# First query products among the rotated-key products, key turns behind the first batch, whole-row input: one encoder layer on 8 cores

## The chip, the cores and the metric

The kernel runs on the 8 cores of one Trainium2 chip, the same program on each. Every core computes 32 of the 256 tokens and reads all weights from HBM itself; nothing is exchanged. The metric is the device time of the slowest core in microseconds (us). The "span" is the time from the first to the last instruction of a core in one profiled execution.

## The reference, cut to what matters

`x` is (1, 256, 2048), float32. One layer:

```
h  = LN_emb(x)
[q|k|v] = h @ W_in            12 dilated heads + 4 differential heads, 128 wide
                              (rotary embedding on the first quarter of each head)
h  = LN1(a*h + [heads] @ W_out)
q  = h @ w_query ; scores against 8x2x128 sub-keys ; top 16 of 16x16 per head
h  = LN2(a*h + sum over 128 experts of gate * gelu(u.h) * v)
```

## The kernel before, in words

**Weights as a stream.** All dense weights are cut into tiles of 1 MB (128 partitions x 2048 float32). SyncE (SP) loads them in a fixed order into a ring of 12 slots: tiles 0 to 3 `w_k_rot` (the rotated part of the keys), 4 to 11 `w_q` for the first pair of head groups, 12 to 17 `w_k`, 18 to 25 `w_q` for the second pair, 26 to 31 `w_k`, 32 to 47 `w_v`, 48 to 63 `w_out`, 64 to 79 `w_query`. A tile's load waits until the tile 12 places earlier is used up (`wait_used`, on the counters `k_used` and `w_used`). Behind the ring come 64 indirect gathers of expert rows (`peer_u`, `peer_v`), issued by GpSimd.

**Start (lines 448 to 700, 1040 to 1092).** `x` is loaded in four pieces of 512 columns, each with rows of 2 KB; VectorE takes statistics of a piece when it is in (line 673), aggregates (676), GpSimd computes the root with a power (472), and VectorE normalizes two tiles of 128 columns at a time (`norm_pair`, 686 and 693). Gain and bias of the norm are spread over the partitions by TensorE (1040); ScalarE copies the bias out. TensorE turns the normalized tiles (`turn_h`, 1065); ScalarE copies a high part in the rounded format, VectorE the low part. `rotated_keys(j)` multiplies two tiles per step with three products each for high and low parts (1078 to 1080), into PSUM banks 2 and 3; it needs the high and low weights that ScalarE (514) and VectorE (734) make.

**After the key products.** TensorE does the query products of the first pair, 8 tiles with 16 matmuls each (1097), then turns the queries (1107) and the keys (1128). Meanwhile ScalarE copies the key rows out (535) and VectorE rotates them (`key_rotation`, 699 to 708) and sums the lambda vectors (753). VectorE rotates the queries, copies the turned keys (860), and only then starts the first of five batches.

**A batch.** `weights_of_queries(b)` (1154) multiplies the queries with the rows of `w_k` into four banks; ScalarE and VectorE copy the result (`qw_out`, 566 and 824), TensorE turns it (`turn_weights`, 1032), ScalarE and VectorE write high and low parts (572, 830), and `scores(b)` (1183 to 1192) multiplies them with h. Batches overlap as TensorE's program order says. Batch 0 and 1 use the same three tiles. Then come the softmax, the products of the probabilities with h (1235 to 1237) and the value products (1260), which free one slot each.

**End.** The last normalization (`wide_norm(1)`, lines 921 to 934) takes statistics, adds epsilon (928), scales a first time (931) while GpSimd computes the power (495), scales a second time (934), and SP stores the result (462).

## Time and profile before

| | |
|---|---|
| Median of 3 runs | 500.18 us (499.23 to 500.35) |
| Profiled execution | 496.95 us |
| Span of its slowest core (core 1) | 494.9 us |
| Spans of the 8 cores | 485.1 to 494.9 us |
| Mean granted TensorE clock, core 1 | 0.714 |
| TensorE matmul busy | 303.5 us (61%) |
| VectorE busy | 183.6 us (37%) |
| ScalarE busy | 64.4 us (13%) |
| GpSimd busy | 100.1 us (20%) |
| Moved by DMA | 155.51 MB, mean 314 GB/s |

Busy shares are averages over stages with different limits; the table by stretch and the waits say which engine or transfer sets the end of a stage. GB/s is what the DMA engines of the core moved. The granted clock is the share of TensorE's full speed (2.4 GHz) that was granted.

### The profile page before, as it was taken

What the parts mean: (1) busy time and instruction counts of PE and PEld (TensorE: products, weight loads), DVE (VectorE), ACT (ScalarE), POOL (GpSimd) and SP (SyncE); (2) the same over time, 40 slices, a digit from 0 to 9 for tenths busy, and PEclk for the clock granted to TensorE, in tenths of its full rate; (3) what the DMA queues carried; (4) which work ended last, traced back from release to release, by engine and by line L of the source; (5) the groups of instructions that cost most, each with busy time, mean ns of one, the idle gap of its engine ahead of it and who ended that gap; (6) DMA issues with size and microseconds to landing.
All of it is one profiled execution on the core that took longest, in us unless ns stands there. A gap on an engine that the chain in (4) does not pass through costs nothing.

```text
span 494.9 us, 5865 instructions; the slowest of 8 cores (485.1 to 494.9 us)
## 1 busy us (share of the span) xinstructions
PE 303.5 (61%) x2512; PEld 143.5 (29%) x2512; DVE 183.6 (37%) x359; ACT 64.4 (13%) x151; POOL 100.1 (20%) x76
## 2 busy tenths in 40 slices
PE   7399978998979999994657621100000366665662
PEld 2177623765349777520222300000000000000000
DVE  2679633241236322200201504999998400000002
ACT  1235113230124221300002000100000000000000
POOL 0100000000000000000000371588888633300000
PEclk9999965799999999977575755555555555555555
DMA  8999999957999399999999999999999999999990
GB/s 191 291 342 340 345 336 317 332 215 227 322 333 375 89 331 319 330 346 332 353 345 344 331 318 346 346 345 340 344 333 327 342 346 341 346 348 316 330 388 26
DMA packets 22582, 155.51 MB, mean 314 GB/s; under 512 B 2454, under 2 KB 2710, under 8 KB 3990
## 3 DMA queue, kind: packets, MB, share of 16 engines
q1 hardware_dynamic: 12896, 87.30, 52.1%
q0 software_dynamic: 9216, 67.11, 39.4%
q10 hardware_dynamic: 444, 0.72, 0.6%
q8 instruction: 20, 0.33, 0.3%
q14 instruction: 6, 0.05, 0.0%
HBM read 154.86 MB, written 0.26 MB: 313 GB/s over the span
## 4 chain that ended last, share of the span: by engine, by line
PE 38%; DMA 26%; issue 16%; POOL 11%; DVE 6%; ACT 1%; another core or an unknown queue 1%; SPq 0%; POOLq 0%; DVEq 0%
DMA ring<-w_query 13%; POOL rows L491 10%; DMA rows<-peer_v,pick_row 10%; PE bank L1154 6%; PE bank L1097 3%; PE bank L1260 3%; DMA h<-x 3%; PE bank L1026 3%; PE bank L1183 2%; PE bank L1032 2%; PE bank L1235 2%; PE bank L1184 2%; PE bank L1185 2%; PE bank L1078 2%; PE bank L1080 2%
## 5 line engine op out<-in xcount | busy, mean ns | idle before, releaser
L1026 PE MATMUL bank<-rows,spread_coef 128*32 128x512 f32 x256 | 60.9, 1043 | 109.3 <-DMA rows<-peer_v,pick_row 109.3
L1010 DVE CUSTOM_DVE_ANT_0 rows<-rows,x_rep 128x2048 f32<-128x2048 f32 x32 | 71.3, 2287 | 2.7 <-DMA rows<-peer_u,pick_row 2.7
L491 POOL DMA_INDIRECT rows<-peer_v,pick_row x32 | 51.0, 1592 | 33.6 <-PE bank L1026 28.7
L491 POOL DMA_INDIRECT rows<-peer_u,pick_row x32 | 45.1, 1410 | 60.7 <-DVE pick_row L985 51.2
L1026 PEld LDWEIGHTS bank<-rows,spread_coef 128*32 128x32 f32 x256 | 6.4, 138 | 163.8 <-DMA rows<-peer_v,pick_row 163.8
L922 DVE BATCH_NORM_STATS2 wide_stats<-bank 128x6 f32<-128x512 f32 x2 | 1.4, 699 | 128.9 <-PE bank L1026 128.9
L477 POOL TENSOR_TENSOR rms<-rms,mhalf 128x4 f32<-128x4 f32 x1 | 1.0, 1017 | 184.0 <-DVE rms L914 184.0
L1335 PE MATMUL bank<-ring,h1T 128*32 128x256 f32 x256 | 24.0, 531 | 16.9 <-DMA ring<-w_query 13.6
L1154 PE MATMUL bank<-ring,qT_rest 32*32 32x512 f32 x416 | 28.7, 730 | 4.6 <-DVE kT L860 1.9
L1026 PE MATMUL bank<-ring,mixT 128*32 128x512 f32 x128 | 19.1, 739 | 8.0 <-DMA ring<-w_out 8.0
L948 DVE MAX8 top_v<-key_s 128x8 f32<-128x128 f32 x4 | 1.0, 286 | 51.2 <-ACT key_s L647 51.2
L1335 PEld LDWEIGHTS bank<-ring,h1T 128*32 128x32 f32 x256 | 9.7, 143 | 30.3 <-DMA ring<-w_query 18.7
L1260 PE MATMUL bank<-ring,zT 128*32 128x128 f32 x512 | 17.2, 276 | 0.4 <-ACT zT L626 0.4
L1183 PE MATMUL bank<-hT,qwT_even 128*128 128x256 f32 x48 | 15.7, 327 | 1.8 <-DVE neg_max L840 1.8
L824 DVE COPY qw<-bank 128x512 f32<-128x512 f32 x10 | 6.4, 686 | 27.7 <-PE bank L1154 27.7
L1097 PE MATMUL bank<-ring,own_hT 128*32 128x256 f32 x256 | 16.3, 395 | 0.0
L1032 PE MATMUL bank<-cst,qw 128*128 128x128 f32 x80 | 13.5, 305 | 3.7 <-ACT qw L566 2.0
L1235 PE MATMUL bank<-probsT_parts,z_h 128*128 128x512 f32 (+2 forms) x38 | 15.6, 411 | 0.0
L1040 PE MATMUL bank<-emb_row,one_row 1*128 1x512 f32 x16 | 13.5, 987 | 3.2 <-DMA emb_row<-emb_gb 3.2
L1260 PEld LDWEIGHTS bank<-ring,zT 128*32 128x32 f32 x512 | 13.1, 109 | 5.4 <-issue 5.2
L1078 PE MATMUL bank<-w_hi,hT 128*128 128x512 f32 x32 | 14.2, 443 | 0.7 <-DVE hT L729 0.7
L885 DVE TENSOR_TENSOR z_h<-h,z_h 128x256 fp32r<-128x256 f32 x16 | 6.5, 424 | 21.1 <-ACT z_h L607 21.1
(183 smaller groups left out, 458.2 us busy)
## 6 DMA issues: line engine op xcount, KB each, us to landing
ring<-w_q SPq DMA_DIRECT2D x16, 1024.0 KB, 28.6
ring<-w_v SPq DMA_DIRECT2D x16, 1024.0 KB, 11.1
ring<-w_out SPq DMA_DIRECT2D x16, 1024.0 KB, 14.3
ring<-w_query SPq DMA_DIRECT2D x16, 1024.0 KB, 32.2
ring<-w_k SPq DMA_DIRECT2D x12, 1024.0 KB, 13.8
ring<-w_k_rot SPq DMA_DIRECT2D x4, 1024.0 KB, 20.6
h<-x SPq DMA_DIRECT2D x4, 512.0 KB, 9.4
keysT<-keys_t SPq DMA_DIRECT2D x1, 1024.0 KB, 18.1
```

The source lines that it names most:

```text
L491: nc.gpsimd.indirect_dma_start(rows[g % ROW_SLOTS][:], None, peer_u if g < PICKS else peer_v, bass.IndirectOffsetOnAxis(pick_row[:, k:k + ...
L1010: nc.vector.tensor_tensor_reduce(u_rows[:], u_rows[:], x_rep[:], 1.0, 0.0, ALU.mult, ALU.add, pre[:, k:k + 1]).then_inc(dotted, 1)
L1026: ins = nc.tensor.matmul(out_bank[n * OWN:(n + 1) * OWN, :], stationary, tile[:, n * W:(n + 1) * W], start=start, stop=stop)
L1032: ins = nc.tensor.transpose(out_bank[:, i * P:(i + 1) * P], src[:, i * P:(i + 1) * P], ident)
L1040: nc.tensor.matmul(bank[in_bank][:], one_row[:], emb_rows[part][:, q * 512:(q + 1) * 512], start=True, stop=True).then_inc(mark, 1)
L1078: nc.tensor.matmul(bank[b][:], high, w_high, start=(kt == 0), stop=False)
L1097: ins = nc.tensor.matmul(bank[Q_BANK][n * OWN:(n + 1) * OWN, 0:PAIR * DH], own_hT[:, kt, :], slot(query_tile(pair, kt))[:, c:c + PAIR * DH ...
L1154: ins = nc.tensor.matmul(bank[QW_BANKS[c]][n * OWN:(n + 1) * OWN, :], qT_rest[rows_r, place_of(b), n * OWN:(n + 1) * OWN], slot(key_tile(b ...
L1183: nc.tensor.matmul(score_bank(b), w_high, high, start=(kt == 0), stop=False)
L1235: nc.tensor.matmul(o, high, p_high, start=(k == 0), stop=False)
L1260: ins = nc.tensor.matmul(bank[b][n * OWN:(n + 1) * OWN, 0:DH], zT[:, kt, i * P + n * OWN:i * P + (n + 1) * OWN], slot(V0 + kt)[:, c:c + DH ...
L1335: ins = nc.tensor.matmul(bank[QUERY_BANK[u]][n * OWN:(n + 1) * OWN, 0:2 * P], h1T[:, i, n_of * OWN:(n_of + 1) * OWN], slot(tile)[:, c:c + ...
```

## The change

What it does:

- `x` comes in two loads of whole rows (8 KB), one for each 128 tokens. VectorE takes the four statistics of the first half, aggregates, then those of the second.
- The first twelve tiles alternate: one of `w_k_rot`, two of `w_q`, four times (`rot_tile`, `load`). The query products of step j stand in TensorE's program ahead of the key products of step j and write bank 1, not 7. Ahead of the loop TensorE waits for all four bias copies.
- The key rows are copied out by ScalarE and VectorE in parallel. VectorE's order is query copies, key copy, key rotation, query rotation, `qw_out(0)`, kT copies. TensorE turns the keys (banks 4 and 7, not 4 and 6) and the rotated queries behind batch 0; `scores(0)` waits for the kT copies. ScalarE waits for the key rotation before its `qw_out(0)`, since the temporary of the rotation lies in `qw`.
- The lambda sums and their Exp stand behind the low parts of batch 0.
- The last root is a square root on ScalarE with four one-element VectorE instructions behind it (a reciprocal and one Newton step); a dummy square root stands ahead.

```diff
-            for q in range(4):
-                c = slice(q * 512, (q + 1) * 512)
-                sp.dma_start(h[:, :, c], x_v[:, :, c]).then_inc(x_in[q], 16)
+            for t in range(T):
+                sp.dma_start(h[:, t, :], x_v[:, t, :]).then_inc(x_in[t], 16)
...
+        if tile < FRONT:
+            i, j = divmod(tile, 1 + QUERIES_PER_ROT)
+            source = w_k_rot[i] if j == 0 else w_q[i * QUERIES_PER_ROT + j - 1]
...
-    K_BANKS, KT_BANKS = (2, 3), (4, 6)
-    Q_BANK = 7
+    K_BANKS, KT_BANKS = (2, 3), (4, 7)
+    Q_BANKS = (1, 7)
...
 (VectorE)
-            for q in range(4):
-                dve.wait_ge(x_in[q], 16)
-                for t in range(T):
+            for t in range(T):
+                dve.wait_ge(x_in[t], 16)
+                for q in range(4):
...
             queries_out(0)
+            wait_used(dve, rot_tile(ROT_TILES - 1))
+            nc.vector.tensor_copy(k_rows[:, 1, :], bank[K_BANKS[1]][:]).then_inc(k_out_dve, 1)
+            dve.wait_ge(k_out_dve, 1)
+            dve.wait_ge(k_out_act, 1)
+            for stage in (key_rotation(...) + key_rotation(...)):
+                stage()
             query_rotation(0)
+            qw_out(0)
             for half, b in enumerate(KT_BANKS):
...
-            qw_out(0)
             qwT_low(0)
+            lambda_sums()
             qw_out(1)
             qwT_low(1)
+            lambda_difference()
...
                 dve.wait_ge(wide_root, which + 1)
+                if which == 1:
+                    done(nc.vector.reciprocal(root[:, 1:2], root[:, 0:1]))
+                    done(nc.vector.scalar_tensor_tensor(root[:, 2:3], root[:, 1:2], -0.5, root[:, 1:2], ...))
+                    done(nc.vector.scalar_tensor_tensor(root[:, 3:4], root[:, 2:3], rstd[:, 0, 0:1], ...))
+                    done(nc.vector.scalar_tensor_tensor(rstd[:, 0, 1:2], root[:, 1:2], 1.5, root[:, 3:4], ...))
...
 (ScalarE)
             queries_out(0)
+            wait_used(act, rot_tile(ROT_TILES - 1))
+            nc.scalar.copy(k_rows[:, 0, :], bank[K_BANKS[0]][:]).then_inc(k_out_act, 1)
             queries_copied(0)
+            act.wait_ge(k_roped, 2)
+            qw_out(0)
             rotated_queries_copied(0)
-            qw_out(0)
             qwT_high(0)
+            act.wait_ge(lam_sums, 2)
+            nc.scalar.activation(lams[:, 2:4], lams[:, 0:2], ACT.Exp).then_inc(lam_exps, 1)
...
+            nc.scalar.activation(root_in[:], gate_s[:, 0, 0:1], ACT.Sqrt)
+            act.wait_ge(wide_var, 2)
+            nc.scalar.activation(root[:, 0:1], rstd[:, 0, 0:1], ACT.Sqrt).then_inc(wide_root, 1)
...
 (TensorE)
             turn_h(0)
+            pe.wait_ge(emb_b_out, 4)
             for j in range(KT // 2):
                 if j + 1 < KT // 2:
                     turn_h(j + 1)
+                pe.wait_ge(h_hi, j + 1)
+                queries(0, j)
                 rotated_keys(j)
...
             weights_of_queries(0)
+            turn_keys()
             turn_rotated_queries(0)
```

## Rows read from the trace of the kernel before

**Rows 1.** The page, core 1: granted TensorE clock in tenths, 40 slices of 12.4 us.
```profile
PEclk9999965799999999977575755555555555555555
```

**Rows 2.** Windows, core 1: stretch, length, five engines' busy, clock, DMA share, GB/s.
```profile
20.00:90.00 70.00, 61.52 (x419) 34.96 (x419) 41.58 (x102) 21.92 (x50) 1.11 (x3) 0.82 0.99 337
100.00:125.00 25.00, 22.76 (x279) 15.19 (x267) 6.92 (x16) 4.63 (x10) 0.00 (x0) 1.00 0.64 222
155.00:170.00 15.00, 13.93 (x151) 12.88 (x150) 6.20 (x18) 5.80 (x17) 0.00 (x0) 1.00 0.40 148
170.00:480.00 310.00, 152.81 (x1217) 50.68 (x1219) 104.61 (x171) 17.54 (x46) 97.66 (x66) 0.61 0.99 339
```

**Rows 3.** Lines 1260 and 934, core 0, then core 1: durations, first and last start.
```profile
L1260 PEld LDWEIGHTS bank<-ring,zT x512: 106/110/110, 158.2 to 195.6; 128*32 128x32 f32 x171
L934 DVE SCALAR_TENSOR_TENSOR final<-final,rstd,gains x1: 750/750/750, 479.6 to 479.6; 128x512 f32<-128x512 f32 x1
...
L1260 PEld LDWEIGHTS bank<-ring,zT x512: 106/110/110, 166.5 to 203.9; 128*32 128x32 f32 x171
L934 DVE SCALAR_TENSOR_TENSOR final<-final,rstd,gains x1: 753/753/753, 489.4 to 489.4; 128x512 f32<-128x512 f32 x1
```

**Rows 4.** Timeline, core 0 (one row), then core 1: start, duration, engine, line.
```profile
14.25 1.29 DVE L673 BATCH_NORM_STATS2 emb_stats<-h 128x6 f32<-128x512 f32 x2 [0.60 <-DMA h<-x]
...
17.63 1.29 DVE L673 BATCH_NORM_STATS2 emb_stats<-h 128x6 f32<-128x512 f32 x2 [3.94 <-DMA h<-x]
...
21.08 0.62 ACT L514 CAST w_hi<-ring 128x512 fp32r<-128x512 f32 x1 [9.70 <-DMA ring<-w_k_rot]
...
24.97 0.79 PE L1078 MATMUL bank<-w_hi,hT 128*128 128x512 f32 x1 [0.69 <-DVE hT L729]
```

**Rows 5.** Windows, core 1, while the input arrives.
```profile
4.00:5.00 1.00, 1.00 (x2) 0.00 (x0) 0.12 (x1) 0.50 (x1) 0.00 (x0) 1.00 0.97 193
```

**Rows 6.** Chain of waits, core 1: start, duration, engine, line.
```profile
35.57 0.23 PE bank L1078
...
55.07 7.74 PE bank L1097 x128
```

**Rows 7.** Timeline, core 1, between the query products and the first batch.
```profile
56.29 0.56 DVE L699 TENSOR_TENSOR k_rope_tmp<-k_rows,cst 128x384 f32<-128x384 f32 x1 [2.51 <-ACT k_rows L535]
...
60.62 0.28 DVE L708 TENSOR_TENSOR k_rows<-k_rows,k_rope_tmp 128x128 f32<-128x128 f32 x1
...
64.03 0.18 DVE L699 TENSOR_TENSOR q_rope_tmp<-q_turned,cst 128x16 f32<-128x16 f32 x1
...
66.28 1.29 DVE L860 COPY kT<-bank 128x512 f32<-128x512 f32 x2
```

**Rows 8.** Timeline, core 1, batches 0 and 1; the last row is core 5's batch 1.
```profile
75.54 1.29 DVE L824 COPY qw<-bank 128x512 f32<-128x512 f32 x2 [7.97 <-PE bank L1154]
...
79.10 0.69 DVE L830 TENSOR_TENSOR qwT_even<-bank,qwT_even 128x512 fp32r<-128x512 f32 x1 [2.27 <-ACT qwT_even L572]
...
81.81 8.21 PE L1154 MATMUL bank<-ring,qT_rest 32*32 32x512 f32 x64
...
80.71 3.52 PE L1154 MATMUL bank<-ring,qT_rest 32*32 32x512 f32 x48 [0.15 <-PE bank L1154]
```

**Rows 9.** Windows, core 1: two gaps filled with transposes, before batch 0 and after batch 3.
```profile
63.00:68.00 5.00, 1.93 (x19) 1.61 (x27) 4.27 (x22) 1.15 (x6) 0.00 (x0) 0.81 1.00 351
135.90:141.00 5.10, 3.09 (x28) 2.47 (x24) 2.89 (x5) 3.34 (x7) 0.00 (x0) 1.00 0.98 344
```

**Rows 10.** Timeline, core 1: a chained one-element pair, and the last normalization.
```profile
312.55 0.15 DVE L992 RECIPROCAL gate_s<-gate_s 128x1 f32<-128x1 f32 x1
...
312.74 0.29 DVE L993 TENSOR_SCALAR gate<-gate_e,gate_s 128x16 f32<-128x16 f32 x1
...
488.76 0.57 POOL L495 TENSOR_TENSOR rstd<-rstd,mhalf 128x1 f32<-128x1 f32 x1 [56.03 <-DVE rstd L928]
489.44 0.75 DVE L934 SCALAR_TENSOR_TENSOR final<-final,rstd,gains 128x512 f32<-128x512 f32 x1
```

More of the change, by code:

```diff
@@ L189, in encoder_layer @@
     q_rope_tmp = take("q_rope_tmp", [P, 2, PAIR * HALF_DIL])
-    row_max = take("row_max", [P, 1])
+    root_in = take("root_in", [P, 1])
+    root = take("root", [P, 4])
     neg_max = take("neg_max", [P, BATCHES])
@@ L291, in encoder_layer @@
     sem = nc.alloc_semaphore
-    x_in = [sem(f"x_in{q}") for q in range(4)]
+    x_in = [sem(f"x_in{t}") for t in range(T)]
     emb_in = [sem("emb_g_in"), sem("emb_b_in")]
@@ L305, in encoder_layer @@
     wk_hi, wk_lo, k_used = sem("wk_hi"), sem("wk_lo"), sem("k_used")
-    k_out, k_roped, k_turned, k_copied = (sem("k_" + n) for n in ("out", "roped", "turned", "copied"))
+    k_out_act, k_out_dve, k_roped, k_turned, k_copied = (sem("k_" + n) for n in (
+        "out_act", "out_dve", "roped", "turned", "copied"))
     lam_sums, lam_exps = sem("lam_sums"), sem("lam_exps")
@@ L338, in load @@
             source = next(array[tile - first] for array, first in (
-                (w_query, E0), (w_out, O0), (w_v, V0), (w_k_rot, 0)) if tile >= first)
+                (w_query, E0), (w_out, O0), (w_v, V0)) if tile >= first)
         return eng.dma_start(slot(tile)[:], source).then_inc(w_in[tile % SLOTS], 16)
@@ L349, in wait_used, with rot_weights, rot_weights_low @@
     def wait_used(eng, tile):
-        if tile < ROT_TILES:
-            eng.wait_ge(k_used, (tile + 1) * (KT // ROT_TILES))
+        i, j = divmod(tile, 1 + QUERIES_PER_ROT)
+        if tile < FRONT and j == 0:
+            eng.wait_ge(k_used, (i + 1) * (KT // ROT_TILES))
+        elif tile < FRONT:
+            eng.wait_ge(w_used, i * QUERIES_PER_ROT + j)
         else:
             eng.wait_ge(w_used, tile - ROT_TILES + 1)
-    def rot_weights(buf, kt):
-        tile, part = divmod(kt, KT // ROT_TILES)
-        return buf[tile][:, part * HEADS * ROT:(part + 1) * HEADS * ROT]
+    def rot_weights(kt):
+        i, part = divmod(kt, KT // ROT_TILES)
+        return ring[rot_tile(i)][:, part * HEADS * ROT:(part + 1) * HEADS * ROT]
+    def rot_weights_low(kt):
+        i, part = divmod(kt, KT // ROT_TILES)
+        return ring_lo[i][:, part * HEADS * ROT:(part + 1) * HEADS * ROT]
     def wait_row(eng, g):
@@ L529, in _ @@
                     weight_hi(2 * j + 3)
[L530 to L535 removed]
             def queries_out(pair):
                 wait_used(act, query_tile(pair, KT - 1))
[L539 removed]
+                r, queries_of = slice(0, P // 2), bank[Q_BANKS[pair]]
                 if pair == 0:
@@ L1100, in queries @@
                 ins.then_inc(w_used, 1)
+            turn_h(0)
+            pe.wait_ge(emb_b_out, 4)
+            for j in range(KT // 2):
+                if j + 1 < KT // 2:
+                    turn_h(j + 1)
+                pe.wait_ge(h_hi, j + 1)
+                queries(0, j)
+                rotated_keys(j)
+                if j in GAIN_AFTER:
+                    spread_gain(GAIN_AFTER[j])
             def turn_queries(pair):
@@ L1118, in turn_rotated_queries, with turn_keys @@
                 ins.then_inc(q_rot_turned, 1)
-            for tile in range(QUERY_TILES):
-                queries(0, tile)
             turn_queries(0)
-            pe.wait_ge(k_roped, 2)
-            for n in range(N):
-                for t in range(T):
-                    c = n % 2 * S + t * P
-                    ins = nc.tensor.transpose(bank[KT_BANKS[n // 2]][:, c:c + P],
-                                              k_rows[:, t, n * HEADS_ROT:(n + 1) * HEADS_ROT], ident)
-                if n % 2 == 1:
-                    ins.then_inc(k_turned, 1)
+            def turn_keys():
+                pe.wait_ge(k_roped, 2)
+                for n in range(N):
+                    for t in range(T):
+                        c = n % 2 * S + t * P
+                        ins = nc.tensor.transpose(bank[KT_BANKS[n // 2]][:, c:c + P],
+                                                  k_rows[:, t, n * HEADS_ROT:(n + 1) * HEADS_ROT], ident)
+                    if n % 2 == 1:
+                        ins.then_inc(k_turned, 1)
             def weights_of_queries(b):
```

87 lines of the change are left out of this document (42 added, 45 removed).

## The prediction

> **What bounds the kernel now.** I read the page first, then the table by stretch, then the two ends of the stream on each core, then the timeline. The table by stretch [rows 2] shows a kernel that lives on its HBM stream: from 170 to 480 us the DMA engines are busy 0.99 of the time at 339 GB/s, and from 20 to 90 us the same at 337. Between lie two holes: 100 to 125 us at 222 GB/s and 155 to 170 us at 148. In both the ring of 12 slots is full and TensorE frees no slot. The ends say what a hole costs: core 0 starts its first value product at 158.2 us and its last normalization at 479.6, 321.4 later; core 1 goes from 166.5 to 489.4, 322.9 [rows 3]. The same two lines of the other six cores give 321.2 to 324.5. So behind the first value product everything is stream and has a fixed length, and whatever brings that product forward brings the end forward, until the stream itself can't deliver in time. The time is decided in the first 166 us, which are a chain of TensorE, VectorE and ScalarE. Its start is the input: the last piece of x reaches VectorE at 17.63 us on core 1, at 14.25 on core 0 [rows 4]. From about 62 to 92 us the granted clock sinks to half [rows 1]. I work on core 1, the slowest (span 494.9, profiled execution 496.95).
>
> **Whole-row input.** Four loads with 2 KB rows become two with 8 KB rows, on the same queue ahead of the same tiles; SP also issues two DMAs fewer. While x arrives the engines are busy 0.97 and move only 193 GB/s [rows 5]; with the ring's 8 KB rows the same share moves 337 to 339 [rows 2]. Best case: 2.1 MB of x and 0.7 MB of small loads beside it at 337 GB/s is 8.3 us from the first byte at about 2.2, so 10.5 us. Worst case: no gain, 17.63. I take 11.5, near the best, since the nearest row for 8 KB pieces is the ring's. The price: behind the last arrival stand four statistics instructions, not two (2 x 0.65 us more), less 0.2 for one aggregate that is done early: +1.1. First rotated-key product before: 24.97 - 17.63 = 7.34 behind x [rows 4]; now 8.4.
> The Trainium skill (DMA: Bandwidth & Descriptors, Specifications) puts line rate at transfers of 512 B and more; by that rule 2 KB rows are as good as 8 KB ones, x lands when it did, and this part is worth -1.1. The two rates above speak against it; it is a rival below.
>
> **Query products between the key products.** No matmul is added or dropped: 128 query products in 7.74 us and key products at 0.23 us [rows 6] once TensorE is at full clock. Before, first key product to last query product is 24.97 to 62.81, 37.84 us with TensorE busy throughout. Now the first query group (16, 0.97 us; 1.9 at the half clock of the start, where a key product takes 0.43) fills part of the wait for the low parts, but it also waits for turn 1 and for the four bias copies; I put the first key product at x + 9.7 and the rest at 37.84 - 0.97 = 36.9. End E = 11.5 + 9.7 + 36.9 = 58.1, against 62.81. Does the ring feed it? First tile 3.45 us behind x (21.08 - 17.63 [rows 4]), each further 1 MB 3.11 us at 337 GB/s: the last query tile is the 12th, at 14.95 + 11 x 3.11 = 49.2; it is wanted at about 54.4. VectorE has some 3.7 us of work in a step that grows from 3.2 to 4.2, so it is covered. If the cover went, each tile late would cost its lateness, once.
>
> **Turns of the keys behind batch 0.** Before: queries end 62.81, then query copies, turns, query rotation, kT copies to 67.57, batch 0 at 67.71, 4.9 us. Now the query copies lie beside the last key products. Behind E stand one copy of each key half on two engines (0.6), the copy of the turned queries (0.5), handoffs (0.3): batch 0 at E + 1.4. The third tile of w_k, the 15th, lands at 14.95 + 14 x 3.11 = 58.5, wanted at 59.5: a margin of 1 us. The new critical engine is VectorE: key copy to E + 0.75; key rotation, 12 instructions, 56.29 to 60.90 = 4.6 (before, hidden under the queries); query rotation 64.03 to 66.28 = 2.25 [rows 7]; qw copies 1.29 [rows 8]; kT copies 1.29 [rows 7]; two low parts at 0.69 [rows 8], for which TensorE's third and fourth turns wait; a last turn 0.45 and handoffs 0.3. Sum: batch 1 at E + 12.3 = 70.4, against 81.81 [rows 8]: 11.4 gained. Batch 0's own length matters only beyond E + 7.6. ScalarE's added wait on the key rotation holds back its qw copies, but these need the end of batch 0 anyway, at about the same moment. The lambda work (some 1.0 us of VectorE, one Exp and a table load) moves into the 7 us in which both engines wait for batch 1: nothing; uncovered it would cost 1 to 2.5 us.
>
> **Clock.** Batch 1 took 8.1 us at half clock on core 1; core 5 ran three of the four steps in 3.52 at full clock [rows 8], so 4.7 for all. The clock fell after the gap of 4.9 us before batch 0, where TensorE was busy 1.93 of 5 us; after batch 3 it was busy 3.09 of 5.1 and the granted clock stayed 1.00 [rows 9]. The new gap before batch 0 is 1.4 us with a turn in it; the one between batches 0 and 1 is 6 us with some 3.5 busy, like the second row. I take the full clock: 3.4 for batch 1, and 1.1 for the first 2.5 us of the scores behind it, still at half before. Bounds: 0, and 4.5.
>
> **Loads.** Same tiles, other order; every slot is asked for earlier. Tile 44 must be in when the first value product ends or the stream binds: 14.95 + 43 x 3.11 = 148.7 against 166.5 - 15.9 + 1 = 151.6. So the first hole closes and 3 us of the second are left.
>
> **Last root.** GpSimd's power ended 0.1 us before it was needed [rows 10], hidden under the first scaling. The root on ScalarE hides there too (its table comes with a dummy root earlier), but four chained one-element instructions on VectorE stand behind it; such a step is 0.19 (312.55 to 312.74 [rows 10]): +0.8 - 0.1 = +0.7, on the path.
>
> **Sum** for core 1: 11.4 + 3.4 + 1.1 = 15.9 at the first value product, 0.7 back at the end: 15.2. The slowest core need not be core 1: its stretch to the end is 322.9, the longest 324.5, so 1.6 back. 496.95 - 13.6 = 483.3. The median of the runs shown, 500.18, is 3.2 above the profiled execution; with the same 13.6 off it is **486.6**.
>
> **Rivals.** (1) Row size doesn't matter and x lands when it did: 11.5 instead of 17.63 falls away, 6.1 less, 492.7. For: the stream is also uneven in the first 15 us for reasons that rows don't name. (2) The clock stays at half from batch 0 on: 4.5 of the sum is lost and batch 0 (7.7 long) ends at E + 9.1, holding VectorE's copies back 1.5, and the turns double, 0.5: 493.1. For: core 1 did so. The Trainium skill says (TensorE: Matmul & The Clock Gate, Part 4: PE-mode transpose) that transposes do not count as activity for the clock in the way of other matmuls; this gap is mostly turns. The second row of [rows 9] was such a gap too and kept 1.00, so I don't follow it. (3) The stream binds: at 320 GB/s, under that of any long stretch here, tile 44 lands at 14.95 + 43 x 3.28 = 156, 4.4 late: 491.0. (4) Slower than before: the narrow query products (32 of 128 columns) among the key products keep TensorE at 1.2 GHz through the whole loop. The 23.3 us between 31.8, where the key products went from 0.43 to 0.23 us, and 55.07 then take twice that: +23.3 - 13.6, 509.9. It decides once the half clock lasts some 14 us of loop longer than now. Against: query products run among scores from 114 us on at clock 1.00 [rows 2], and 7.74 us of them alone did not halve it [rows 6].
>
> **Chances.** Forecast 0.57, (1) 0.15, (2) 0.13, (3) 0.09, (4) 0.03; 0.03 is left for smaller waits that eat it all. A measurement here tells 0.2% (1.0 us) from no change. Faster 0.94, same 0.02, slower 0.04. Range: below, x at 10.5, a slowest core no worse than core 1 and an unlucky median before, 480; above, past rivals (1) to (3), singly, 494.
>
> **What would show it.** x statistics of the last row start near 11.5; the last key product ends near 58 and batch 0 starts 1.4 later; kT copies come after qw copies; batch 1 starts near 70 with granted clock 1.00; the stretch 100 to 125 us moves some 337 GB/s and a hole of about 3 us is left before the first value product, near 151; from there to the last normalization again 321 to 325 us; four short instructions on VectorE before the last one. The prediction is wrong if x lands after 15, if batch 1 waits for anything but VectorE, or if the first value product moves and the end does not.

## The result, and the profile after

The changed kernel takes 493.66 us (median of 4 runs, 492.53 to 494.69) against 500.26 for the kernel before (4 runs, 499.23 to 501.27): ratio 0.9867, 95% interval 0.9845 to 0.989. That is 6.6 us off, where 13.6 were forecast (486.6). The profiled execution took 492.53 us, its slowest core (5) has a span of 490.7. On another chip the same kernel was later run again beside the kernel before: 488.62 against 496.98, ratio 0.9833 (0.9808 to 0.9858), 8.4 us. In some executions one die runs at a lower clock than the other, whatever the kernel: these are in no ratio, and of the kernel before with dummy matmuls only the cores at the full level are read (0, 1, 4 and 5; 0 to 5 in an earlier execution of it).

The page of the changed kernel, core 5 (granted clock in tenths and GB/s, 40 slices of 12.3 us; the first answers [rows 1]):

```profile
span 490.7 us, 5880 instructions; the slowest of 8 cores (486.2 to 490.7 us)
...
PEclk9999969999999999795665755555555555555555
...
GB/s 211 296 335 339 337 346 324 324 296 297 319 340 241 217 311 345 333 341 342 339 339 321 336 327 343 330 343 330 343 339 337 339 337 317 338 338 337 339 349 65
```

In [rows 1] slices 6, 7 and 8 stood at 6, 5 and 7; now only slice 6, from 61 to 74 us, is low. The table by stretch, same core (columns as in [rows 2]):

```profile
62.00:68.00 6.00, 2.63 (x26) 0.48 (x32) 5.73 (x20) 0.79 (x2) 0.00 (x0) 0.76 0.99 352
68.00:74.00 6.00, 5.75 (x51) 0.95 (x36) 1.53 (x10) 0.28 (x1) 0.00 (x0) 0.50 1.01 336
74.00:80.00 6.00, 4.91 (x42) 3.41 (x40) 4.41 (x8) 3.57 (x7) 0.00 (x0) 0.89 1.01 325
80.00:86.00 6.00, 5.62 (x75) 2.77 (x68) 2.66 (x8) 1.33 (x4) 0.00 (x0) 1.00 0.99 324
100.00:125.00 25.00, 22.46 (x245) 14.79 (x244) 6.58 (x22) 3.69 (x10) 0.00 (x0) 1.00 0.94 302
150.00:165.00 15.00, 13.92 (x168) 12.21 (x167) 5.39 (x15) 4.39 (x12) 0.00 (x0) 1.00 0.47 171
```

The first hole of the stream (222 GB/s in [rows 2]) is nearly closed at 302, the second is not (171). TensorE still runs at half clock (0.50) from 68 to 74 us, during batch 0. The timeline of core 5 (start, duration, engine, line, idle time before and who ended it), from the input to the last normalization:

```profile
13.18 2.47 DVE L697 BATCH_NORM_STATS2 emb_stats<-h 128x6 f32<-128x512 f32 x4 [2.60 <-DMA h<-x]
...
17.45 0.62 ACT L534 CAST w_hi<-ring 128x512 fp32r<-128x512 f32 x1 [3.85 <-DMA ring<-w_k_rot]
...
22.79 1.93 PE L1127 MATMUL bank<-ring,own_hT 128*32 128x256 f32 x16 [1.80 <-DMA ring<-w_q]
...
24.65 0.80 PE L1116 MATMUL bank<-w_hi,hT 128*128 128x512 f32 x1
...
61.38 0.40 PE L1118 MATMUL bank<-w_hi,hT 128*128 128x512 f32 x1
...
65.36 8.21 PE L1193 MATMUL bank<-ring,qT_rest 32*32 32x512 f32 x64 [3.25 <-DMA ring<-w_k]
...
73.67 1.29 DVE L831 COPY qw<-bank 128x512 f32<-128x512 f32 x2 [4.41 <-PE bank L1193]
...
79.12 4.74 PE L1193 MATMUL bank<-ring,qT_rest 32*32 32x512 f32 x64
...
83.78 0.38 PE L1224 MATMUL bank<-hT,qwT_even 128*128 128x256 f32 x1
...
486.01 0.20 ACT L685 ACTIVATE root<-rstd 128x1 f32<-128x1 f32 x1 [100.14 <-DVE rstd L959]
486.67 0.16 DVE L966 RECIPROCAL root<-root 128x1 f32<-128x1 f32 x1
486.87 0.16 DVE L967 SCALAR_TENSOR_TENSOR root<-root 128x1 f32<-128x1 f32 x1
487.06 0.22 DVE L968 SCALAR_TENSOR_TENSOR root<-root,rstd 128x1 f32<-128x1 f32 x1
487.31 0.16 DVE L970 SCALAR_TENSOR_TENSOR rstd<-root 128x1 f32<-128x1 f32 x1
487.51 0.75 DVE L972 SCALAR_TENSOR_TENSOR final<-final,rstd,gains 128x512 f32<-128x512 f32 x1
488.29 0.35 SPq L484 DMA_DIRECT2D wide_out<-final  x1
```

The row at 65.36 is the one to read. Batch 0 did not start 1.4 us behind the last key product (end 61.78) but 3.6 us behind it; TensorE sat idle for 3.25 of these, and what ended the wait was a tile of `w_k`. Then batch 0 took 8.21 us, at half clock. VectorE, forecast as the critical engine, had its rotations done and waited 4.41 us for batch 0 (row at 73.67): the second batch waited for the first, and not for VectorE. Batch 1 ran at full clock, 4.74. The chain of waits names the same transfer, from issue to landing:

```profile
35.73 29.29 DMA ring<-w_k
```

First value product (line 1302, was 1260) and last normalization of core 5, as in [rows 3]:

```profile
L1302 PEld LDWEIGHTS bank<-ring,zT x512: 106/110/110, 159.2 to 196.6; 128*32 128x32 f32 x171
...
L972 DVE SCALAR_TENSOR_TENSOR final<-final,rstd,gains x1: 751/751/751, 487.5 to 487.5; 128x512 f32<-128x512 f32 x1
```

The miss in the profiled execution adds up. Forecast for core 1 were a first value product at 150.6 (166.5 - 15.9) and the last normalization 322.9 + 1.6 + 0.7 = 325.2 behind it. Core 5 shows 159.3, 8.7 late, and 328.2, 3.0 more. Of the 8.7:

- 3.7 lie ahead of the last key product (61.78 against 58.1): x is in 1.7 later than forecast, the first key product stands 11.5 behind x and not 9.7, and the loop is 0.2 longer.
- 2.2 are the wait for the third tile of `w_k` (batch 0 stands 3.6 behind the last key product, not 1.4).
- 2.8 lie between batch 0 and the first scores product (18.4 against 15.6 = 70.4 + 4.7 - 59.5), at half clock.

From there to the value product it is 75.5, as forecast. Behind the store stand 2.25 us less than before, which the forecast had not counted (experiment 5). Together 9.45; the span is 490.7 where 483.3 - 2.05 = 481.25 was forecast.

### The profile page after: what moved, and what is told of

Its sections match the earlier page's. It is cut to its first block, busy times and chain, and to the rows that moved or that the text cites. A ratio compares the mean times of both kernels' runs of the same rounds, so it can differ in the third digit from the quotient of the medians.

```text
span 490.7 us, 5880 instructions; the slowest of 8 cores (486.2 to 490.7 us)
## 1 busy us (share of the span) xinstructions
PE 300.5 (61%) x2512; PEld 139.9 (29%) x2512; DVE 185.7 (38%) x364; ACT 65.4 (13%) x153; POOL 84.2 (17%) x75
## 4 chain that ended last, share of the span: by engine, by line
PE 44%; another core or an unknown queue 24%; DMA 24%; DVE 4%; ACT 1%; issue 1%; SPq 0%; POOL 0%
PE bank L1064 15%; DMA ring<-w_query 14%; DMA ring<-w_k 6%; PE bank L1193 5%; DMA ring<-w_q 4%; PE bank L1302 3%; PE bank L1224 2%; PE bank L1127 2%; PE bank L1277 2%; PE bank L1225 2%; PE bank L1226 2%; PE bank L1070 2%; PE bank L1278 1%; PE bank L1279 1%
## 5 line engine op out<-in xcount | busy, mean ns | idle before, releaser
L1064 PE MATMUL bank<-rows,spread_coef 128*32 128x512 f32 x256 | 61.9, 1060 | 120.1 <-DMA rows<-peer_v,pick_row 120.1
L1048 DVE CUSTOM_DVE_ANT_0 rows<-rows,x_rep 128x2048 f32<-128x2048 f32 x32 | 72.2, 2288 | 11.4 <-DMA rows<-peer_u,pick_row 11.4
L513 POOL DMA_INDIRECT rows<-peer_u,pick_row x32 | 46.4, 1449 | 51.2 <-DVE pick_row L1023 43.1
L513 POOL DMA_INDIRECT rows<-peer_v,pick_row x32 | 34.4, 1075 | 61.5 <-PE bank L1064 31.3
L1377 PE MATMUL bank<-ring,h1T 128*32 128x256 f32 x256 | 23.9, 526 | 18.4 <-DMA ring<-w_query 15.2
L1193 PE MATMUL bank<-ring,qT_rest 32*32 32x512 f32 x416 | 25.6, 670 | 5.9 <-DMA ring<-w_k 3.3
L1127 PE MATMUL bank<-ring,own_hT 128*32 128x256 f32 x256 | 18.0, 400 | 1.8 <-DMA ring<-w_q 1.8
L1302 PE MATMUL bank<-ring,zT 128*32 128x128 f32 x512 | 17.2, 275 | 0.4 <-ACT zT L646 0.4
L1078 PE MATMUL bank<-emb_row,one_row 1*128 1x512 f32 x16 | 13.2, 970 | 5.5 <-DMA emb_row<-emb_gb 5.5
L1277 PE MATMUL bank<-probsT_parts,z_h 128*128 128x512 f32 (+2 forms) x38 | 15.6, 410 | 0.0
L916 DVE TENSOR_TENSOR z_h<-h,z_h 128x256 fp32r<-128x256 f32 x16 | 6.5, 423 | 21.1 <-ACT z_h L627 21.1
L1278 PE MATMUL bank<-probsT_parts,z_h 128*128 128x512 f32 (+2 forms) x38 | 14.0, 367 | 0.0
L1070 PE MATMUL bank<-cst,qw 128*128 128x128 f32 x80 | 12.0, 275 | 3.1 <-DVE qwT_odd L837 1.1
## 6 DMA issues: line engine op xcount, KB each, us to landing
ring<-w_v SPq DMA_DIRECT2D x16, 1024.0 KB, 12.4
```

What stands on the lines that cost most here:

```text
L513: nc.gpsimd.indirect_dma_start(rows[g % ROW_SLOTS][:], None, peer_u if g < PICKS else peer_v, bass.IndirectOffsetOnAxis(pick_row[:, k:k + ...
L1048: nc.vector.tensor_tensor_reduce(u_rows[:], u_rows[:], x_rep[:], 1.0, 0.0, ALU.mult, ALU.add, pre[:, k:k + 1]).then_inc(dotted, 1)
L1064: ins = nc.tensor.matmul(out_bank[n * OWN:(n + 1) * OWN, :], stationary, tile[:, n * W:(n + 1) * W], start=start, stop=stop)
L1070: ins = nc.tensor.transpose(out_bank[:, i * P:(i + 1) * P], src[:, i * P:(i + 1) * P], ident)
L1127: ins = nc.tensor.matmul(bank[Q_BANKS[pair]][n * OWN:(n + 1) * OWN, 0:PAIR * DH], own_hT[:, kt, :], slot(query_tile(pair, kt))[:, c:c + PA ...
L1193: ins = nc.tensor.matmul(bank[QW_BANKS[c]][n * OWN:(n + 1) * OWN, :], qT_rest[rows_r, place_of(b), n * OWN:(n + 1) * OWN], slot(key_tile(b ...
```

## The experiments

Each kernel ran on a chip together with the kernel before. Ratios of one group were measured together: the changed kernel again, query products behind the keys and root back on GpSimd; `x` in four pieces, half of `w_q`'s bytes and 12 dummy matmuls; whole rows, moved turns and 12 dummies with late small loads; 16 dummies and the kernel before with 11. A dummy is a matmul whose result nobody reads. "b0", "scores" and "value" are the starts of batch 0, of the first scores product and of the first value product, over the 8 cores of the profiled execution. The kernel before has b0 63.3 to 67.7, scores 82.8 to 89.9, value 158.3 to 166.5.

| Run | Ratio (95%) | b0 | scores | value |
|---|---|---|---|---|
| changed kernel again | 0.9833 (0.9808-0.9858) | 60.4-63.3 | 75.0-81.6 | 151.7-158.6 |
| x in four pieces again | 0.9819 (0.9797-0.9841) | 61.2-64.0 | 75.8-82.5 | 151.5-158.2 |
| only whole-row input | 0.9953 (0.9934-0.9973) | 61.1-64.2 | 81.3-86.9 | 156.8-164.5 |
| only moved turns (and root) | 0.9849 (0.9819-0.9879) | 61.5-64.8 | 79.6-83.3 | 155.1-159.7 |
| query products behind the keys | 0.9847 (0.9826-0.9867) | 61.1-64.1 | 78.6-82.4 | 154.1-158.6 |
| half of w_q's bytes | 0.9801 (0.9744-0.9859) | 59.4-62.5 | 74.8-81.4 | 150.4-158.2 |
| 12 dummy matmuls | 0.9775 (0.9753-0.9797) | 61.6-63.4 | 75.7-77.5 | 151.2-154.5 |
| 12 dummies, late small loads | 0.9732 (0.9701-0.9762) | 60.8-62.4 | 74.9-76.5 | 150.5-153.5 |
| 16 dummies, late small loads | 0.9713 (0.9696-0.9731) | 61.8-63.5 | 75.9-77.6 | 151.3-153.1 |
| kernel before, 11 dummies | 0.9883 (0.9841-0.9924) | 63.2-67.4 | 77.4-84.4 | 154.4-161.3 |
| root back on GpSimd | 0.9865 (0.9843-0.9886) | 59.6-64.3 | 74.6-83.5 | 150.1-160.5 |

**1. Is it the late tile? Half of w_q's bytes.** It loads only half of each of the first eight `w_q` tiles, so the stream ahead of `w_k` is 4 MB shorter. Both halves of the query products read the half that is there: the same matmuls, though not the layer's result.

```diff
+            if j > 0:
+                half = slice(0, D // 2)
+                return eng.dma_start(slot(tile)[:, half], w_q[...][:, half]).then_inc(w_in[tile % SLOTS], 16)
```

> The changed kernel, but of each of the eight w_q tiles of the first pair only the first half is loaded, and both halves of the products read it: the same matmuls, 4 MB less ahead of w_k. Theory A (batch 0 waits for the third w_k tile, which lands at 63 to 65 us, and this wait also halves the clock): batch 0 starts 1.4 us behind the last key product (near 61), its steps take 1.2 us and not 2.0, batch 1 starts about 12.5 us behind the last key product (near 73, against 77 to 79), and the first value product comes 4 to 6 us earlier; the end follows it. Rival D (VectorE's chain sets batch 1 whatever the tile does): batch 1 stays within 1 us of 17.5 behind the last key product.

Timeline, batches 0 and 1, core 3, then core 1:

```profile
59.57 4.74 PE L1197 MATMUL bank<-ring,qT_rest 32*32 32x512 f32 x64 [0.73 <-ACT qT_rest L573]
70.29 4.74 PE L1197 MATMUL bank<-ring,qT_rest 32*32 32x512 f32 x64
...
61.80 4.74 PE L1197 MATMUL bank<-ring,qT_rest 32*32 32x512 f32 x64 [0.73 <-ACT qT_rest L573]
73.23 8.21 PE L1197 MATMUL bank<-ring,qT_rest 32*32 32x512 f32 x64
```

On all 8 cores batch 0 now starts 1.06 us behind the last key product, waits for the copy of the turned queries and not for a tile, and takes 4.74 us. So the tile set its start, and without the wait for it the clock holds in batch 0. Core 3 is the forecast come true: last key product done at 58.5 (58.1 forecast), batch 0 at 59.6 (59.5), batch 1 at 70.3 (70.4), value product at 150.4 (150.6). So the chain behind the last key product was worked out rightly and the tile's arrival wrongly. Core 1 shows what is left: batch 1 at half clock, behind a gap of 6.7 us that TensorE filled in part with turns. The clock fell in that second gap on four cores (0, 1, 2 and 6) and held on four, and cores 1 and 2 are the latest, value product at 158.2, as late as the slowest core of the changed kernel again (158.6). The mean first value product is 4.2 us earlier than in the first profile, as expected, but only 1.2 earlier than in the changed kernel again. So the time gains little: 0.9801, with an interval (0.9744 to 0.9859) that holds the 0.9833 of the changed kernel and does not reach the forecast ratio of 0.9728 (486.6 over 500.18).

**2. Does the wait cost through the clock? The changed kernel again, and dummy matmuls.** The dummies stand behind the query turns, ahead of batch 0, and multiply the turned `h` into a bank that nobody reads.

```diff
             turn_queries(0)
+            for i in range(12):
+                nc.tensor.matmul(bank[0][:], hT[:, i, 0, 0:P], hT[:, i, :, :]..., start=True, stop=True)
```

> The changed kernel itself once more, beside the others of this call, since kernels of different calls differ by more than the parts under dispute. Theory F (the 328 us from the first value product to the last normalization, against 321 to 325 before, are the change's doing): 326 to 328 again. Theory G (that was the one execution; four kernels with the same stream behind that point took 321 to 325): 321 to 325, and a ratio to before nearer 0.978 than 0.987.

> The changed kernel with 12 more matmuls (rounded format, 128 x 128 by 512 columns, into a free bank) between the turn of the queries and batch 0, where TensorE waits 2.3 to 3.5 us for the third w_k tile; they are pure filler and change no result. Theory A with the clock as a separate step: the granted clock stays high, batch 0 takes 4.9 instead of 7.2 to 8.2 us, VectorE's copies of it start 2 to 3 us earlier, batch 1 and the first value product come 2 to 3.5 us earlier and the end by 1.5 to 3. Rival E (the clock is low for another reason than the gap, such as the narrow batch itself): batch 0 keeps 7 to 8 us and the time is that of the changed kernel or up to 0.5 more.

The changed kernel again has 322.7 to 324.9 us from the first value product to the last normalization, so the 326.4 to 328.3 of the first profile are not the change's doing; its ratio, 0.9833, is nearer to the first one (0.9867) than to the 0.978 that was expected with this. Batches 0 and 1 and its first scores product, core 6, then core 5:

```profile
60.44 4.73 PE L1193 MATMUL bank<-ring,qT_rest 32*32 32x512 f32 x64 [1.56 <-DMA ring<-w_k]
70.33 4.74 PE L1193 MATMUL bank<-ring,qT_rest 32*32 32x512 f32 x64
75.00 0.38 PE L1224 MATMUL bank<-hT,qwT_even 128*128 128x256 f32 x1
...
63.25 8.20 PE L1193 MATMUL bank<-ring,qT_rest 32*32 32x512 f32 x64 [3.10 <-DMA ring<-w_k]
76.83 4.74 PE L1193 MATMUL bank<-ring,qT_rest 32*32 32x512 f32 x64
81.50 0.39 PE L1224 MATMUL bank<-hT,qwT_even 128*128 128x256 f32 x1
```

The same program in one execution: core 6 idled 1.56 us before batch 0 and has its scores 14.6 us behind its start; core 5 idled 3.10 and needs 18.2. Cores 1, 2, 4 and 6 (idle 0.92 to 1.71) kept the clock in batch 0, cores 0, 3, 5 and 7 (2.05 to 3.10) lost it. With the dummies all 8 cores have batch 0 in 4.74 and scores 14.1 us behind its start, so the rival, that the narrow batch lowers the clock by itself, falls. The ratio goes from 0.9833 to 0.9775; the two intervals don't meet, but the kernels were not measured together. A repeat of the dummies at a third time gave 0.9767 (0.9734 to 0.98), again below the interval of the changed kernel:

> The changed kernel with the 12 filler matmuls again, to have it in one call with the next kernel: ratio to before 0.975 to 0.980, no core over 17.5 us from the last key product to the scores of batch 0.

**3. How much of the gain is the clock alone? The kernel before with dummies.** Four ahead of the query turns, seven behind the key turns; nothing of the change.

> The kernel before, with 11 dummy matmuls (128x512, 0.23 us at full clock) in the two gaps around the turns ahead of batch 0: 4 ahead of the query turns, 7 behind the key turns. Nothing of the change is in it. Theory (the clock behind the gap is most of what the change won): granted clock 1.00 from 62 to 86 us, batch 0 to first scores product about 14.2 us instead of 19 to 22, first value product 152 to 159 us, time about 489, ratio 0.98 to 0.987, as much as the whole change. Rival (the moved key turns shorten the chain through VectorE by themselves): the dummies cost as much as they give, ratio 0.99 to 1.00.

TensorE's timeline, core 0:

```profile
59.26 1.20 PE L1123 MATMUL bank<-hT 128*128 128x512 f32 x4
...
61.85 1.86 PE L1136 MATMUL bank<-hT 128*128 128x512 f32 x7
64.27 4.73 PE L1160 MATMUL bank<-ring,qT_rest 32*32 32x512 f32 x64 [0.56 <-DVE kT L860]
...
73.83 4.74 PE L1160 MATMUL bank<-ring,qT_rest 32*32 32x512 f32 x64
78.50 0.39 PE L1189 MATMUL bank<-hT,qwT_even 128*128 128x256 f32 x1
```

Batch 0 to scores is 14.2 us on cores 0 and 5, against 18.9 to 22.7 in the kernel before, and nearly as much as in the changed kernel with dummies (14.1). Batch 0 starts 4.9 us behind the last query product, as in the kernel before, so the dummies stand in time in which TensorE waited. Ratio 0.9883: 5.8 us, from eleven matmuls whose result nobody reads. That is a little less than the 0.98 to 0.987 that was expected, but the interval (0.9841 to 0.9924) stays below 1, and the rival, that they cost what they give, falls. Cores 1 and 4 lost the clock in batch 1, scores 18.4 and 15.7 behind batch 0. In an earlier execution five of six cores had 14.2 and one 15.6. Why the second gap costs the clock on some cores and not on others is not shown.

**4. The three parts apart.** Only whole rows, in the kernel before; only moved turns (`x` in four pieces, tiles in the old order, query products behind the loop; the key copy on two engines and the new root are kept); the change without whole rows; the change without the interleaving.

```diff
 (x in four pieces)
-            for t in range(T):
-                sp.dma_start(h[:, t, :], x_v[:, t, :]).then_inc(x_in[t], 16)
+            for q in range(4):
+                sp.dma_start(h[:, :, c], x_v[:, :, c]).then_inc(x_in[q], 16)
 (query products behind the keys; rot_tile(i) = i)
-                queries(0, j)
                 rotated_keys(j)
+            for tile in range(QUERY_TILES):
+                queries(0, tile)
```

> The kernel before with whole-row x alone, a second time, since the executions of the first try were disturbed ones. On the undisturbed die of that try the last x statistics started at 13.5 to 14.4 us and scores of batch 0 at 81.0 to 86.7, against 82.8 to 89.9 in the kernel before. Theory A': whole rows bring the slowest cores forward: 1 to 3 us faster than before. Rival: within 1 us of before.

> The changed kernel with both x and the loads and query products as before, so that the moved key turns, the key copy on two engines and the last root are what is left. Theory A': it saves what lies between last query product and scores of batch 0 (24.5 to 27.6 us before, 21 to 23 in the kernel without the interleave), less 0.8 at the end: 2 to 4 us faster than before, ratio 0.992 to 0.996, and with x_only2's gain it adds up to most of the change's 8. Rival: the turns give all of it (7 or more).

> The changed kernel with x in four pieces of 512 columns again (2 KB rows), all else kept. Theory A (the first 12 us are slow whatever the rows of x are; in the changed kernel 8 KB rows also moved only 150 to 300 GB/s there, and mean GB/s from 0 to 60 us stood at 311 before and 308 after): the first value product stays within 1.5 us of 156 to 159 us, and the time within 1.5 us of the changed kernel's 493.7. Rival B (whole rows made the gain of 7): the value product and the time come back by 4 to 7 us, about 499.

> The changed kernel with the interleave undone: loads in the old order and all query products behind the key products; whole rows, the moved key turns, the split copy and the last root stay. Theory A: key and query products together end where they did (near 57 to 58), but the query copies now stand behind them, so batch 0 starts 2.5 us behind the last query product if the third w_k tile is in, near 61 to 63; it costs 0 to 2 us against the changed kernel. Rival H (the interleave carries the gain): 4 us or more slower than the changed kernel.

Whole rows alone give 2.3 us. Moved turns with the new root give 7.5, where 2 to 4 were expected: here the rival came true. The whole gives 8.4, less than the two together. Taking whole rows or the interleaving out of the changed kernel moves nothing that the intervals tell (0.9819 and 0.9847 against 0.9833). The starts say why.

Whole rows: x does land earlier (its last statistics begin at 12.0 to 13.3 us in the two profiles of the changed kernel, against 14.5 to 17.2 in four pieces), but batch 0 starts at 60.4 to 63.3 against 61.2 to 64.0, since it waits for the 15th tile on most cores, and the stream ahead of that tile holds the same bytes in either form. Whether the size of the rows or the number of loads brings x forward, these runs don't separate.

The interleaving: it costs in the products and gives behind them. With it the first key product comes at 22.9 us and the last product ends at 59.8 (means of the cores), without it at 20.8 and 57.3, since the first query products stand ahead of the keys and wait for their tile. Batch 0 starts at 62.0 against 62.3. What it gives is the clock: batch 0 ran in 4.73 us on four cores of the changed kernel again and on six with `x` in four pieces, but on none without the interleaving (6.87 to 8.21), and on none with only moved turns. There it takes no late tile: cores 0, 2 and 6 waited for the query copies and their turn, and lost the clock too.

Only moved turns, core 0:

```profile
61.45 0.52 PE L1146 MATMUL bank<-cst,q_rest 128*128 128x128 f32 x3 [1.37 <-DVE q_rest L782]
62.54 7.82 PE L1191 MATMUL bank<-ring,qT_rest 32*32 32x512 f32 x64 [0.57 <-ACT qT_rest L566]
```

The mean first value product is 1.7 us earlier with the interleaving (154.9 against 156.7), but the slowest core, which sets the time, stands at 158.6 in both.

Only whole rows, batches 0 and 1, core 1:

```profile
63.69 8.20 PE L1152 MATMUL bank<-ring,qT_rest 32*32 32x512 f32 x64 [3.60 <-DMA ring<-w_k]
78.26 5.61 PE L1152 MATMUL bank<-ring,qT_rest 32*32 32x512 f32 x64
```

On this core batch 0 starts 4.0 us earlier than in the kernel before (63.69 against 67.71), with x in 5.3 earlier; over the 8 cores the mean is 2.2 (62.8 against 65.0). On four cores, 1, 3, 5 and 6, batch 0 now waits for `w_k` in this kernel too, which it did on none before. It runs at half clock for most of its length in both (8.20 and 7.73 us).

**5. The last root.** Back on GpSimd, as a power.

```diff
+            pool.wait_ge(wide_var, 2)
+            nc.gpsimd.tensor_tensor(rstd[:, 0, 1:2], rstd[:, 0, 0:1], mhalf[:, 0:1], ALU.pow).then_inc(wide_root, 1)
 (ScalarE's two square roots and VectorE's four instructions are gone)
```

> The changed kernel with the last root on GpSimd again. Expected from the trace: 0.77 us less between the two last scalings (0.88 in the changed kernel, 0.11 before), so 0.5 to 1 us faster than the changed kernel; rival I (the GpSimd instruction costs something at the end that the old trace hid): no difference, or slower.

488.62 to 490.07 (medians of the executions in the ratios): 1.5 us slower where 0.5 to 1 faster was expected, intervals 0.9808 to 0.9858 and 0.9843 to 0.9886, which still meet. The same step in the version with 12 dummies and late small loads has the same sign (483.24 to 486.91), and its intervals meet too. The trace shows the place. With the root on GpSimd, core 0:

```profile
481.96 0.57 POOL L517 TENSOR_TENSOR rstd<-rstd,mhalf 128x1 f32<-128x1 f32 x1 [54.91 <-DVE rstd L957]
482.64 0.75 DVE L963 SCALAR_TENSOR_TENSOR final<-final,rstd,gains 128x512 f32<-128x512 f32 x1
483.42 0.35 SPq L484 DMA_DIRECT2D wide_out<-final  x1
```

The span ends at 488.1, 4.7 us behind the issue of the store; in the changed kernel, core 5, it is 490.7 - 488.29 = 2.4. So it is everywhere: 4.6 to 4.7 us on every core in all eight profiled executions whose last root is on GpSimd (six kernels, the one before among them), and 2.4 to 2.6 on every core in all twelve with the root on ScalarE (nine kernels). The store lands 2.0 us behind its issue in either, so what is left behind the landing is 2.6 to 2.7 us in the one form and about 0.4 in the other. Counted from the end of GpSimd's power it is 5.6 us (489.33 to 494.9 on core 1 of the kernel before, 482.53 to 488.1 here). Power and store stand a fixed 0.9 us apart in all these kernels, so the trace can't tell from which of the two the end is counted, and it names no instruction behind the store. What is shown is the price: the root on ScalarE gives 2.25 back behind the store and costs 0.77 in front, 1.5 us won, and 1.5 measured.

**6. A version that beats both.** The dummies, and two small loads of ScalarE's queue (`gain_h`, `lamv`) issued behind the loop and not at the start.

> As warm2, and the two small loads that are needed late (head gains and lambdas, 0.26 MB in 1 KB rows) are issued behind the key loop, not at the start. If small rows slow the first 12 us, x and the first query tile land 1 to 3 us earlier and the time falls by as much; if only their bytes count, 0.8 us; if the start is slow for other reasons and TensorE is the bound from the first product on, under 0.5.

> The changed kernel with 16 dummy matmuls instead of 12 between the last query turn and batch 0, and the two small loads of ScalarE's queue issued behind the loop. Theory: the 12 dummies (2.8 us) left a gap where the third tile of w_k comes over 4 us behind the last key product; 16 (3.7 us) cover more of these, so the clock stays 1.00 on all cores, batch 0 to scores 14.1 us everywhere, time 483 to 485, ratio 0.970 to 0.976. Rival (these dummies come ahead of batch 0 and hold it back where the tile is early): first value products 0.5 to 1 us later than with 12, ratio 0.976 to 0.98.

Sixteen dummies: table by stretch (62 to 86 us) and TensorE's timeline, core 5.

```profile
62.00:68.00 6.00, 5.62 (x71) 1.69 (x70) 4.80 (x24) 0.00 (x0) 0.00 (x0) 1.00 0.97 292
68.00:74.00 6.00, 4.91 (x51) 3.06 (x43) 4.81 (x8) 3.86 (x7) 0.00 (x0) 1.00 1.02 344
...
59.67 3.90 PE L1161 MATMUL bank<-hT 128*128 128x512 f32 x16
63.51 4.74 PE L1196 MATMUL bank<-ring,qT_rest 32*32 32x512 f32 x64
...
72.93 4.74 PE L1196 MATMUL bank<-ring,qT_rest 32*32 32x512 f32 x64
```

Ratio 0.9713: 14.3 us under the kernel before (three executions from 481.96 to 482.82), the best that was run. That is the size of the forecast, but not by its path: the forecast had no dummies, and batch 0 at 59.5. The clock is 1.00 from 62 to 86 us on all 8 cores, batch 0 to scores 14.1 on all. The value products start at 151.3 to 153.1 as forecast, and the stream does not bind: from there to the last normalization it is 323.2 to 325.0 us, as before. The price of the dummies is visible too: batch 0 starts 3.9 us behind the last key product even where its tile was in earlier. With twelve dummies, one repeat lost the clock on cores 3 and 5, where the tile came late, but the ratios of sixteen and twelve (0.9713 and 0.9732) can't be told apart.

The late small loads did not bring x forward (12.2 us in both forms, mean of the cores), but the first query product starts 1.2 us earlier (19.9 against 21.1). Against twelve dummies alone, measured together with them, the time is 484.4 against 485.65, with intervals that meet.

Two more runs: twelve dummies with the query products behind the keys took 484.29 us against 483.24 without that, intervals that meet (the ratios of this group, 0.9543 and 0.9512, are not to be set beside the others, since the kernel before stood at 506.47 us in it, some 10 above its other medians). Eight dummies, four pieces and the root on GpSimd gave 0.9835 where 0.970 to 0.975 was expected. Batch 0 runs at full clock on all 8 cores there, but x is in at 16.0 us and batch 0 starts at 63.7 (means), 1.6 later than in the changed kernel measured beside it, and the end holds the 1.5 us of experiment 5. A held clock alone does not make the gain.

> The same with the query products behind the key products again. With clock and batch 0 settled by the filler, what does the interleave give? If it hides the query copies (1.4 against 2.5 us behind the last product, and the filler now stands behind them): 1 to 3 us slower than the first kernel of this call. If the third w_k tile sets batch 0 in both: within 1 us.

> The changed kernel with x in four pieces, eight filler matmuls ahead of batch 0 and the last root on GpSimd. Theory A: batch 0 starts by 64 and runs at full clock on every core, first value products at 151 to 154 us on all cores; 3 to 5 us faster than the changed kernel of the same call and about 2 faster than the four pieces or the filler alone (ratio to before 0.970 to 0.975).

## Why the prediction missed, by its steps

Two steps failed: the arrival of the tiles ("Does the ring feed it?"), and the price of a late one, which was put at its lateness alone. By each step:

- **Everything behind the first value product is fixed.** Held within some us: last normalization minus first value product is 321 to 328 us in all profiled executions. But the 321 to 325 that the prediction named was missed in the first profile of the changed kernel, 326.4 to 328.3 (of which 0.77 is the root); its repeat has 322.7 to 324.9. In the first profile the stream ran nearly 1% slower from 200 to 450 us (335 to 336 GB/s on the 8 cores, against 338 to 339 in the repeat, at a DMA share of 0.99 to 1.00 in both), which is some 2 of these 3 us; why it did is open. So some of the distance between forecast and result is luck: the repeat gained 8.4 us, not 6.6.
- **Whole-row input, x at 11.5.** Right in kind, too large. Core 1 lands at 12.8, core 5 at 13.2, against 17.63 on core 1 [rows 4] and 15.54 on core 5 before. The step failed in what it was worth: an earlier x moves the first product, not the stream. The Trainium skill (DMA: Bandwidth & Descriptors, Specifications) puts line rate at 512 B and more. Over the first 60 us the mean of the 8 cores is 311 GB/s with 2 KB rows and 308 with 8 KB rows, so the trace agrees with this rule for the stream as a whole, and the 193 of [rows 5] was not the price of its row size: core 5 with whole rows moved 146 GB/s from 6 to 8 us. Rival (1), that x lands when it did, fell all the same.
- **"Does the ring feed it?"** This is the step that failed first. The third tile of `w_k` was put at 14.95 + 14 x 3.11 = 58.5, one us ahead of its need. On core 5 the first tile is there at 17.45, 2.5 late (1.7 from x, 0.8 behind it), and the next 14 take (65.36 - 17.45) / 14 = 3.42 us each and not 3.11, 4.4 together. Two things are in the 4.4. The law used a rate of full flow (337) for a stretch that moved 326 on this core (18 to 60 us), 1.5 us. And it took a tile for landed when its bytes have passed: by 65 us 249 x 18 + 326 x 42 + 346 x 5 = 19.9 MB had come in, which less x and the small loads is 16 tiles, and the 15th had just landed. Loads in flight that share the engines would do that; the landing of each tile by itself is not shown.
- **Loop of 36.9, E at 58.1.** Length held (24.65 to 61.78, 37.1). E was 57.5 to 62.3, and 58.6 to 60.9 in the repeat, late since x was 0.8 later than 11.5 (mean of the repeat) and the first key product came 10.6 behind x, not 9.7. The tiles were late here too: on core 5 the first query product itself waited 1.80 us for `w_q`.
- **Batch 0 at E + 1.4, batch 1 at E + 12.3.** Right wherever the tile was in and the clock held: E + 1.06 and E + 11.8 on core 3 with half of w_q's bytes, E + 1.9 and E + 11.8 on core 6 of the repeat. In the first profile, with the tile late on every core, batch 0 stands at E + 2.1 to 4.0.
- **Clock.** Batch 1 at full clock held on all 8 cores of the first profile (4.74 in each). That batch 0 would run at full clock hung on the margin of 1 us. Without the wait for the tile it kept the clock on all 8 cores, and with the wait filled by dummies too; but a gap without a late tile can lose it as well (cores 0, 2 and 6 with only moved turns). Rival (2) came half true: it priced 6.5 us, 4.5 of them for a batch 1 at half clock, which did not come in that profile, and 2.0 for batch 0 and the turns, for which 2.5 to 3.0 were measured (18.1 to 18.6 against 15.6). The prediction gave the late tile ("each tile late would cost its lateness, once") a price without the clock: on core 5 the wait cost 2.2 us, and the half clock behind it 2.8 more. The assumption that the second gap keeps the clock "like the second row" of [rows 9] failed where batch 0 was on time: with half of w_q's bytes four of eight cores lost it there. The Trainium skill says (TensorE: Matmul & The Clock Gate, Part 4: PE-mode transpose) that a transpose does not count as activity in the way of other matmuls. That gap is mostly turns, and four cores lost the clock and four kept it, so these runs support the rule in part, and setting it aside on one row was too quick.
- **Moved turns, 11.4.** The term priced as a shorter chain what was in part the clock's. From the last query product to batch 1 it was 19.0 us before; with the clock held by dummies and the old order it is 14.5 (cores 0 and 5), and in the new order 11.8. So the order is worth some 2.7 us and the clock 4.5; the rest of the 11.4 was the earlier E. By starts: with only moved turns the mean batch 0 comes 2.0 us earlier than before (63.0 against 65.0).
- **Loads.** First hole closed as said (302); the second stayed (171 GB/s from 150 to 165 us on core 5), since TensorE reached the value products at 159.3, not 150.6. Rival (3), that the stream binds, falls with sixteen dummies: all bytes are loaded, the value products start at 151.3 to 153.1, and no core waits for a tile of `w_v`.
- **Root, +0.7.** From the first scaling to the second 1.62 us against 0.85 before: +0.77, as said. But the sum stopped at the last normalization. Behind it 2.25 us went, so the part is worth -1.5.
- **Rival (4)**, half clock in the loop: fell; from 27.7 us on the key products of core 5 start 0.23 us apart. The granted clock alone would not tell: it reads 1.00 from 20 to 27 us too, where they take 0.42.

What is settled: the late tile sets the start of batch 0; with it in time, or with the wait filled, batch 0 keeps the clock on all cores. Neither alone brings the forecast gain (ratios 0.9801 and 0.9775, forecast 0.9728); dummies with the late small loads do (0.9732 and 0.9713). What is open: which gap costs the clock on which core; why the tiles of the first 20 us arrive unevenly (between 4 and 14 us, windows of 2 us moved 146 to 327 GB/s at DMA shares of 0.76 to 1.27 with whole rows, and 187 to 276 at 0.92 to 1.03 in four pieces, core 5); and why the stream of the first profile was slower.

## What to carry to other kernels

A margin of 1 us on a transfer is no margin: price the late case with what the idle engine loses next, here some 3 to 4 us of half clock for 2 us of idling. Here the arrival of tile n would have come out right from the bytes over the mean rate since the program's start, and one tile more, not from the rate of full flow. Where an engine must wait ahead of critical work, cheap matmuls in the wait can be worth more than a reordering: eleven of them gave 5.8 us to the kernel before; sixteen, with two small loads moved, took the changed one from 0.9833 to 0.9713, some 6 us, though not measured side by side.

## What was not expected of the hardware

With the last root on GpSimd the span ends 4.6 to 4.7 us behind the store's issue, and with it on ScalarE 2.4 to 2.6, on every core of every profiled execution: an instruction of 0.57 us, hidden under a longer one in the timeline, cost 2.25 us. The cause is not named by any row.

And cores of one execution of one program differ in whether they lose the clock. In the repeat those that idled 0.92 to 1.71 us just before batch 0 kept it and those that idled 2.05 to 3.10 lost it, but this is no rule: with `x` in four pieces core 2 idled 2.15 and kept it (batch 0 in 4.73), and core 3 idled 1.70 and ran it in 7.33; with the root on GpSimd core 1 idled 2.42 and kept it, and core 3 idled 1.87 and lost it. So idle time alone doesn't decide.
